# A two-layer streaming encoder: query weights split by halves, and outputs of the second FFN two inputs behind

**Trace summary.** One profiled execution on the slowest core, in us unless ns is written; L12 is line 12 of the kernel. 1 busy time (PEld: TensorE's weight loads), 2 busy tenths in 40 slices (PEclk: granted clock), 3 DMA queues, 4 the chain that ended last, 5 costly groups with the idle time before them and its releaser, 6 DMA issues.

```text
span 683.9 us, 11056 instructions; the slowest of 8 cores (680.0 to 683.9 us)
## 1 busy us (share of the span) xinstructions
PE 662.1 (97%) x3506; PEld 551.3 (81%) x3506; DVE 470.7 (69%) x651; ACT 354.7 (52%) x512; POOL 87.1 (13%) x60
## 2 busy tenths in 40 slices
PE   8999999999999999999999999999999998999995
PEld 6988878889988878887677988889977797788773
DVE  4852567777452678775986687777677557998874
ACT  4542566546232655645444455554346573867760
POOL 0016600000126500001000000000004660000000
PEclk9999999999999999999999999999999999999998
DMA  7853299747302512247559698966732778899960
GB/s 236 271 208 131 93 247 100 186 123 225 116 31 93 165 53 77 80 152 251 165 160 290 193 262 255 330 209 198 218 115 93 246 236 291 251 301 353 313 224 31
DMA packets 43864, 129.50 MB, mean 189 GB/s; under 512 B 8848, under 2 KB 13520, under 8 KB 43808
## 3 DMA queue, kind: packets, MB, share of 16 engines
q1 hardware_dynamic: 41504, 124.57, 57.2%
q10 hardware_dynamic: 2304, 4.22, 4.2%
HBM read 124.44 MB, written 4.33 MB: 188 GB/s over the span
## 4 chain that ended last, share of the span: by engine, by line
PE 74%; DVE 7%; ACT 5%; SPq 4%; issue 4%; DMA 4%; DVEq 0%; ACTq 0%; POOL 0%; POOLq 0%
PE bank L661 11%; PE bank L663 11%; PE bank L662 11%; PE bank L1580 9%; PE bank L746 5%; SPq L597 4%; PE bank L1581 4%; PE bank L1683 3%; PE bank L1684 3%; PE bank L1685 3%; DMA out_raw<-in_weights 3%; PE bank L747 2%; DVE WL L632 2%; PE bank L894 2%; PE bank L781 2%
## 5 line engine op out<-in xcount | busy, mean ns | idle before, releaser
L632 DVE TENSOR_TENSOR WL<-raw,WH 128x1024 fp32r<-128x1024 f32 x151 | 185.9, 1270 | 46.0 <-ACT WH L623 45.5
L623 ACT ACTIVATE WH<-raw 128x1024 fp32r<-128x1024 f32 x160 | 161.1, 1052 | 31.1 <-DMA raw<-in_weights 22.7
L661 PE MATMUL bank<-WH,XRH 128*128 128x512 f32 x224 | 89.8, 401 | 0.0
L662 PE MATMUL bank<-WL,XRH 128*128 128x512 f32 x224 | 88.4, 395 | 0.0
L663 PE MATMUL bank<-WH,XRL 128*128 128x512 f32 x224 | 88.4, 395 | 0.0
L1580 PE MATMUL bank<-XB,WH 128*128 128x416 f32 x288 | 87.1, 367 | 0.0
L632 DVE TENSOR_TENSOR XRL<-raw,XRH 128x1024 fp32r<-128x1024 f32 x28 | 39.1, 1402 | 57.1 <-ACT XRH L623 57.1
L661 PE MATMUL bank<-WH,XB 128*128 128x512 f32 (+1 forms) x184 | 74.1, 403 | 2.6 <-DVE XB L1550 2.0
L1581 PE MATMUL bank<-XB,WL 128*128 128x208 f32 x288 | 74.1, 257 | 0.0
L663 PE MATMUL bank<-WH,XB 128*128 128x512 f32 (+1 forms) x184 | 72.5, 394 | 0.0
L662 PE MATMUL bank<-WL,XB 128*128 128x512 f32 (+1 forms) x184 | 72.4, 393 | 0.0
(11 more groups left out here) (229 smaller groups left out, 1143.0 us busy)
## 6 DMA issues: line engine op xcount, KB each, us to landing
raw<-in_weights SPq DMA_DIRECT2D x160, 512.0 KB, 8.2
raw<-in_hist SPq DMA_DIRECT2D x28, 512.0 KB, 5.9
bias_raw<-in_weights SPq DMA_DIRECT2D x14, 512.0 KB, 17.3
out_raw<-in_weights SPq DMA_DIRECT2D x8, 512.0 KB, 16.0
bias_scratch<-AO ACTq DMA_DIRECT2D x1, 3712.0 KB, 44.1
R<-in_weights SPq DMA_DIRECT2D x5, 512.0 KB, 12.4
side_raw<-in_weights SPq DMA_DIRECT2D x5, 512.0 KB, 14.0
gainB<-in_ln_gain SPq DMA_DIRECT2D x4, 512.0 KB, 6.4
```

Source lines behind the costliest of these rows:

```text
L623: nc.scalar.activation(hi, raw_of(u), ACT.Copy).then_inc(hi_done, 1)
L632: nc.vector.tensor_tensor(lo, raw_of(u), hi.bitcast(F32), ALU.subtract)\
L661: nc.tensor.matmul(to, sh, wh, start=one, stop=False)
L662: nc.tensor.matmul(to, sh, wl, start=False, stop=False)
```

**Old kernel.**

| | us |
| --- | --- |
| median of 3 runs | 685.83 |
| the three runs | 685.83, 684.8, 692.28 |
| the profiled execution's own time | 685.46 |
| its span on the slowest core (core 5) | 683.9 |
| PE busy | 662.1 (97%) |
| DVE busy | 470.7 (69%) |
| ACT busy | 354.7 (52%) |

**Reference program.**

```python
def swiglu(x, w_in, w_out):
    gate, up = jnp.split(x @ w_in, 2, axis=-1)
    return (jax.nn.silu(gate) * up) @ w_out

# layer 0: HGRN2 mixer; layer 1: sliding-window GQA with sinks (DEPTH = 2)
    for layer in range(DEPTH):
        if layer < N_A:
            mix = hgrn2_mixer(h, w_in_a[layer], lb_all[layer], gnorm_a[layer], w_out_a[layer])
        else:
            j = layer - N_A
            mix = swa_sink_mixer(h, w_q_b[j], k_sh, v_sh, sinks_b[j], w_out_b[j],
                                 bias_meta, bias_band, band_mask)
        h = layer_norm(ALPHA * h + mix, ln_gain[layer, 0], ln_bias[layer, 0])
        h = layer_norm(ALPHA * h + swiglu(h, w_ffn_in[layer], w_ffn_out[layer]),
                       ln_gain[layer, 1], ln_bias[layer, 1])
        if layer == N_A - 1:
            k_flat, v_flat = jnp.split(h @ w_kv, 2, axis=-1)
```

**Change tried.** The first three weight units of the queries (layer 0, group 0) are split in two halves of 512 columns, each with its own count on the semaphores; every other unit counts 2. The wide product of the queries then goes through such a unit by depth, first the four 128-column blocks of the first half and then those of the second. In the second FFN the output product of a step stands behind the input product two steps later (before: one step later), the last transpose stands ahead of the last two outputs, and for steps 1 and 2 the transpose of the step before stands behind the third quarter of the input product. One split of VectorE is moved from between the statistics of the norm before the second FFN to behind that norm's rows, one into the norm of layer 0 (it is now run where `norm_split_vector` calls its last argument), and three filler matmuls are added ahead of the turn of attention batch 2.

```diff
--- before.py
+++ after.py
@@ -62,7 +62,7 @@
 WARM_W = 256
 START_WARM = 9
 NORM_WARM = [7, 1]
-BATCH_WARM = [2, 2, 2]
+BATCH_WARM = [2, 2, 3, 2]
 
 RAW = 7
 RAW_EXTRA = 1
@@ -118,6 +118,7 @@
 
 
 
+HALVED = [("q", 0, k) for k in range(3)]
 MIX_PASSES = {part: [[0, 1, 2, 3]] for part in "qgf"}
 
 
@@ -126,6 +127,7 @@
 
 
 
+LAG = [1, 2]
 STEPS = [[(0, 0), (1, 0), (0, 1), (1, 1)], [(j, 0) for j in range(FG)]]
 
 
@@ -169,11 +171,12 @@
         steps = STEPS[layer]
         for s, (j, t) in enumerate(steps):
             panel(("in", layer, j, t), [("in", layer, j, k) for k in range(4)])
-            if s > 0:
-                jo, to = steps[s - 1]
+            if s >= LAG[layer]:
+                jo, to = steps[s - LAG[layer]]
                 panel(("out", layer, jo, to), [("out", layer, jo, k) for k in range(2)])
         if layer == 1:
-            panel(("out", layer, *steps[-1]), [("out", layer, FG - 1, k) for k in range(2)])
+            for jo, to in steps[-LAG[1]:]:
+                panel(("out", layer, jo, to), [("out", layer, jo, k) for k in range(2)])
             return
         for j in WIDE:
             panel(("in", layer, j, "w"), [("in", layer, j, k) for k in range(4)])
@@ -474,9 +477,9 @@
 
         lo_done, lo_done_pool = sem("lo_done"), sem("lo_done_pool")
 
-        def wait_split(engine, n):
-
-            engine.wait_ge(lo_done_pool if LO_POOL[n] else lo_done, LO_COUNT[n])
+        def wait_split(engine, n, half=1):
+
+            engine.wait_ge(lo_done_pool if LO_POOL[n] else lo_done, 2 * LO_COUNT[n] - 1 + half)
 
         def places(u):
 
@@ -620,17 +623,29 @@
                     act.wait_ge(l_sc, 8 * NG)
                     if PLACE[u] >= RING + EXTRA:
                         act.wait_ge(o_ao, 2 * NG)
-                nc.scalar.activation(hi, raw_of(u), ACT.Copy).then_inc(hi_done, 1)
+                if u in HALVED:
+
+                    for h in range(2):
+                        cols = slice(512 * h, 512 * (h + 1))
+                        nc.scalar.activation(hi[:, cols], raw_of(u)[:, cols], ACT.Copy).then_inc(hi_done, 1)
+                else:
+                    nc.scalar.activation(hi, raw_of(u), ACT.Copy).then_inc(hi_done, 2)
 
         def split_lo(dve, point):
 
             for u in SPLITS[point]:
                 n = UNIT_NO[u]
                 hi, lo, _ = places(u)
-                if not LO_POOL[n]:
-                    dve.wait_ge(hi_done, n + 1)
+                if u in HALVED:
+                    for h in range(2):
+                        cols = slice(512 * h, 512 * (h + 1))
+                        dve.wait_ge(hi_done, 2 * n + 1 + h)
+                        nc.vector.tensor_tensor(lo[:, cols], raw_of(u)[:, cols], hi[:, cols].bitcast(F32), ALU.subtract)\
+                            .then_inc(lo_done, 1)
+                elif not LO_POOL[n]:
+                    dve.wait_ge(hi_done, 2 * n + 2)
                     nc.vector.tensor_tensor(lo, raw_of(u), hi.bitcast(F32), ALU.subtract)\
-                        .then_inc(lo_done, 1)
+                        .then_inc(lo_done, 2)
 
         def split_pool(pool, point):
 
@@ -638,9 +653,9 @@
                 n = UNIT_NO[u]
                 hi, lo, _ = places(u)
                 if LO_POOL[n]:
-                    pool.wait_ge(hi_done, n + 1)
+                    pool.wait_ge(hi_done, 2 * n + 2)
                     nc.gpsimd.tensor_tensor(lo, raw_of(u), hi.bitcast(F32), ALU.subtract)\
-                        .then_inc(lo_done_pool, 1)
+                        .then_inc(lo_done_pool, 2)
 
         def product(pe, name, xh, xl, rows, to, first=True, last=True, between=None):
 
@@ -735,8 +750,23 @@
             units = dict(BLOCKS)[(part, g, f"w{n}")]
             for q, (w, x) in enumerate(units):
                 wait_split(pe, UNIT_NO[x])
+                at = PLACE[w]
+                if w in HALVED:
+
+                    for k in (2 * q, 2 * q + 1):
+                        wait_split(pe, UNIT_NO[w], k % 2)
+                        for m in ms:
+                            if k == 0:
+                                wide_free(pe, part, g, m)
+                            to = bank[WIDE_BANK[m]]
+                            cols = slice(512 * (k % 2) + P * m, 512 * (k % 2) + P * (m + 1))
+                            nc.tensor.matmul(to[:, 0:2 * BOTH], WH[at][:, cols], XB[:, k, :], start=k == 0, stop=False)
+                            i = nc.tensor.matmul(to[:, 0:BOTH], WL[at][:, cols], XB[:, k, 0:BOTH], start=False, stop=False)
+                    i.then_inc(gemm, 1)
+                    if between and q + 1 in between:
+                        between[q + 1]()
+                    continue
                 wait_split(pe, UNIT_NO[w])
-                at = PLACE[w]
                 for m in ms:
                     if q == 0:
                         wide_free(pe, part, g, m)
@@ -1416,7 +1446,7 @@
         def quarter(q):
             return slice(256 * q, 256 * (q + 1))
 
-        def fine_stats(dve, between):
+        def fine_stats(dve):
 
 
 
@@ -1429,8 +1459,6 @@
                 nc.vector.scalar_tensor_tensor(out=r, in0=r, scalar=ALPHA, in1=src, op0=ALU.mult, op1=ALU.add).then_inc(c, 1)
                 dve.wait_ge(c, 2 * q + 1)
                 nc.vector.bn_stats(st[:, 6 * q:6 * q + 6], r).then_inc(c, 1)
-                if q == 1:
-                    between()
             dve.wait_ge(c, 8)
             nc.vector.bn_aggr(st[:, 24:26], st[:, 0:24]).then_inc(c, 1)
             dve.wait_ge(c, 9)
@@ -1717,18 +1745,18 @@
                 if s >= 2:
 
                     pe.wait_ge(f_hid[layer], s - 1)
-                product(pe, ("in", layer, j, t), XH[t], XL[t], n, bank[s % 2][0:n, :], between={2: lambda: middle(s)})
-                if s > 0:
+                product(pe, ("in", layer, j, t), XH[t], XL[t], n, bank[s % 2][0:n, :], between={3 if layer == 1 and s < 3 else 2: lambda: middle(s)})
+                if s >= LAG[layer]:
 
                     between = None
-                    if layer == 1 and s == len(steps) - 1:
-                        between = lambda: turn(s)
                     if layer == 0 and s == 1:
 
                         between = lambda: norm_tensor(pe, norm, 1, ACC[1])
-                    out(s - 1, between)
+                    out(s - LAG[layer], between)
             last = len(steps) - 1
             if layer == 1:
+                turn(last)
+                out(last - 1)
                 out(last)
                 return
             for j in WIDE:
@@ -1807,15 +1835,15 @@
                 if j == 0:
                     if layer == 1:
 
-                        fine_stats(dve, lambda: split_lo(dve, ("ob", 0, 1)))
+                        fine_stats(dve)
                         fine_rows(dve)
+                        split_lo(dve, ("ob", 0, 1))
                     else:
                         if t == 0:
                             norm_stats(dve, norm, 0, parts=(1,))
                             norm_rows(dve, norm, 0)
                             split_lo(dve, ("oa", 1, 1, 0))
-                            split_lo(dve, ("rows", 0))
-                        norm_split_vector(dve, norm, t, ACC[t])
+                        norm_split_vector(dve, norm, t, ACC[t], (lambda: split_lo(dve, ("rows", 0))) if t == 0 else None)
                     if t == 1:
 
                         split_lo(dve, ("in", 0, 0, 0))
@@ -1986,11 +2014,12 @@
             scores(3)
             values(0)
             values(1)
+            keep_clock(ident, const[:, 0:WARM_W], bank[0], BATCH_WARM[2])
             turn(2)
 
             pe.wait_ge(a_lg, BATCHES)
             out_turn(0)
-            keep_clock(ident, const[:, 0:WARM_W], bank[5], BATCH_WARM[2])
+            keep_clock(ident, const[:, 0:WARM_W], bank[5], BATCH_WARM[3])
             turn(3)
             values(2)
             values(3)
```

**Forecast.** TensorE, busy for 97% of the span, was taken as the bound, so only its gaps could be won: 0.5 + 0.2 + 2.0 + 0.3 = 3.0 us, 685.8 to 682.8 us, range 679.5 to 686.5.

**Outcome.** New time over old: 1.0077, so slower.

The changed kernel took 693.15 us (median of 22 runs), the kernel before 686.97 us (22 runs). The ratio is 1.0077, with a 95% interval of 1.0054 to 1.0099: slower by 0.8%, where 0.4% faster had been forecast. Of the 22 runs of the kernel before, 6 lie at 692.3 to 693.4 us and the others at 684.8 to 688.6, while of the changed kernel 20 lie at 691.6 to 694.3, one at 686.32 and one, a run in the chip's slower state that the ratio leaves out, at 766.25.

What follows compares the result with a forecast made beforehand.

Steps and rivals of the forecast that it cites:

- with outputs two inputs behind, a whole product more covers that wait: Second FFN: outputs two inputs behind cover TensorE's wait for the hidden rows; 2.0 us counted of 3.7 us idle.
- The clock as a gain: In 540 to 560 us: the granted clock of 0.91 may rise with the three filler matmuls, 0.3 us.
- The moved split: Norm before the second FFN: moving VectorE's 1.21 us split brings the statistics forward about 0.8 us; 0.2 us counted.
- The way named to the other side: Second FFN: late split, VectorE full, delays first weights and each later load; about 687.5 us; no chance of its own.
- The start: Kernel start: halved splits let the first product start about 1.1 us earlier, part given back to load pace; 0.5 us.
- all the gaps that the forecast counted: TensorE idle in the second FFN: 1.14 us in 594 to 600, 1.64 in 640 to 660, 0.93 in 660 to 675.

**Why the prediction was wrong.**

The prediction was 682.8 us, 3.0 us faster, in four terms. The kernel became 6.2 us slower (686.97 to 693.15 us, ratio 1.0077).

**The main cause of the measured outcome** is TensorE's granted clock in the second FFN. In the profile of the changed kernel four cores are held at 0.81 from about 584 us to the end and finish at 691.8 us (median), while the other four finish at 682.6 us. The time of a run is that of its slowest core, so one held pair is enough. In 21 of the 22 runs of the changed kernel at least one pair of cores had a mean clock below 0.98; apart from one run of 766.25 us they took 691.6 to 694.3 us, and the one run without such a pair took 686.32 us, like the 16 runs of the kernel before at 684.8 to 688.6 us. Of that kernel only 6 of 22 runs lie at 692.3 to 693.4 us. On a chip where pairs were held in every run of both kernels, the two differed by 0.28% only, and on one where no profiled core was held to the end, none of four kernels with parts of the change was more than 0.30% slower. So most of the 0.8% is that the changed kernel met the 0.81 more often.

Why it does is open. The clock falls between 583 and 585 us on the four cores, before the first output product left out and before the new wait, so neither of these starts it; the first transpose that was moved by a quarter of a product falls in the same two microseconds, and is not ruled out. What stands ahead of it is a somewhat fuller TensorE: 13.8 us busy of 560 to 575 (median of the cores), where it was 13.4 in the kernel before, which may be only because its norm comes earlier. But cores 0 and 1, which were not held, show the same 13.8 us as the held ones. The chip on which the parts were tried apart showed no such cores, and the other one too many of them. Nor is a drift of the chip between the runs of the two kernels excluded: one chip ran the kernel before at 714.1 us and some minutes later at 693.5 us.

**The step that failed first: "with outputs two inputs behind, a whole product more covers that wait", 2.0 us gained.** With that order alone the kernel took 689.97 us beside 688.16 (ratio 1.0029), 2.0 us lost. I read the idle time as waits mostly for the hidden rows (`HWL`, the low part of what VectorE makes of a step). The wait for those did go. But a transpose still stands within each input product, and it needs `HB`, VectorE's product of the step, which it makes only after its weight splits. Before, an output product lay ahead of the transpose and covered that; at the first steps the new order takes it away, 12 matmuls fewer with 6 more of the input product in their place. TensorE comes 1.4 us earlier, `HB` is ready about 1 us later, and TensorE waits 2.76 to 2.96 us (on cores with a full clock), where it had waited 0.40 and 0.76 us. Behind that wait the clock fell for some microseconds on part of the cores as well: on 21 of 32 in the profiles of the whole change and of its three variants with the new order, and on none of 16 in those of the kernel before and of the change with the old order. Later on, waits of 0.78, 0.86 and 0.55 us for the hidden rows became waits of 0.94 and 1.05 us for `HB` on the same core. What bounded both was VectorE, full in that stretch, as the forecast itself said; it took a part off the gain for that, and had no term for a longer wait.

**The clock as a gain, 0.3 us.** The forecast was that the granted clock of 0.91 in 540 to 560 may rise with three filler matmuls. It did: in 545 to 555 the clock fell on 10 of 24 cores in the three kernels without these fillers (the kernel before, the new order alone, and the change without them) and on none of 24 in three kernels with them. What that is worth was not seen: the whole change without the fillers and the change without the new order but with them had the same ratio (1.0007). The forecast had no term for a clock that falls under full work, and this is where most of the 6 us are.

**The moved split, 0.8 us at the norm and 0.2 us in the sum.** The first figure was right: TensorE's wait in that norm fell from 1.41 to 0.58 us on every core. What it gave back depends on the order. With the old one the waits for `HB` grew by 0.89 us and the kernel was the same as before (1.0007), so the gain was nothing. With the new order the wait for `HB` grew by 0.2 us only, since VectorE otherwise stood idle there for 0.84 us. There the kernel with the split moved, without the fillers, stood at 1.0007, and with the split back and the fillers in at 1.0030; the two differ in the fillers too.

**The way named to the other side,** a late split that delays the FFN's first weights, to 687.5 us, was not what happened. What the late split delayed was `HB`, by 0.89 us in the old order and 0.2 us in the new one, against 0.83 us gained at the norm, and the kernel with the new order and the split in its old place was not faster (690.19 us beside 688.16).

**The start, 0.5 us.** TensorE's first product came 0.9 us earlier by the medians of the cores (8.5 for 9.4 us), where about 1.1 us had been forecast, but nothing was left at 41 us, where the median of the cores was 0.5 us later than before. The forecast kept about half of the gain; the runs show none of it. That the pace of the loads took it is argued only (ScalarE waits 2.39 us for the first unit of core 5, 1.33 and 1.79 us for the next two); the halves were not tried alone.

**What to carry to other kernels.**

Before an output product is pushed further behind its input, list everything that was hidden behind it: here it covered not only the wait for its own operand, but the time that VectorE needed to make the next one. If the producer is full, delaying the consumer only moves the wait to another instruction; the producer's order has to change too. When TensorE is 97% busy on eight cores, look at every core's clock and at all the runs before a change of 0.5% is forecast or judged: a change of sustained clock on a pair of cores (9 us here) is worth more than all the gaps that the forecast counted (3.7 us).

**What the hardware showed that was not expected.**

- A third level of the granted clock, 0.81, that begins under a full TensorE and in the changed kernel's profile lasts to the end: 584 to 692 us on core 7. It takes cores in pairs (2 and 3, 6 and 7) and costs 9.2 us here, by the two medians in one profile.
- How often it comes differs by chip and by time: in the profiles of four kernels with parts of the change on one chip no core of 32 held it to the end; on another chip it took 32 of 40 pairs in the kernel before, and had that kernel at 714.1 us earlier and at 693.5 us later. In the slower of these two times it came and went within one execution.
- The wait of 2 to 3 us was followed by a lower clock on part of the cores only: 0.63 in 594 to 600 on core 7, but 1.00 on core 1, which waited longer (2.96 us against 2.05). With a level of 1.2 GHz as 0.5, core 2 was close to it in 594 to 596 (0.55). The Trainium skill, "TensorE: Matmul & The Clock Gate", section "Part 1: The HAM clock gate", says that the gate drops the array to 1.2 GHz after idleness; the drop on cores 2 and 7 agrees, and core 1 shows that the same wait need not bring it.
- Three filler matmuls ahead of the turn of attention batch 2 went with the end of a dip of the clock at 545 to 555 us: it stands on 10 of 24 cores in three profiles without them and on none of 24 in three with them, all of executions in which no core was held at 0.81 that early.
